# Memory rows and the bias table made in the S5 mixer's gated stage, the bias maps loaded in quarters

## The diff under test

The memory rows are loaded into `offs` and a new tile `rows2` when the S5 scan has ended, their statistics and norms are made by VectorE between the additions of blocks 0, 1 and their transposes stand in block 2. The last block's output products stay together. The bias table's product stands after block 0, its store in the gated stage. The eight loads of the bias maps are issued in four pairs, at four points between the last block's start and the fifth slot of keys and values.

```diff
@@ s5_tensor
         outs(0, 40)
+        pe.wait_ge(mix_loaded, 32)
+        nc.tensor.matmul(bank[7][0:16, :], rtab[:, :], rhot[:, :], start=True, stop=True).then_inc(bias_done, 1)
         gate(2, 44, 0)
         outs(1, 48, 1)
         gate(3, 52, 1)
-        outs(2, 56)
+        pe.wait_ge(o5l_ready, 3)
+        for c in range(4):
+            out_products_of(pe, claims, At(S5_SLOT + 56), c, c % 2)
+            if c == 1:
+                pe.wait_ge(rvec_ready, 1)
+                turn_groups(pe, 4, memory, 0, 4)
+        turn_groups(pe, 4, memory, 4, 8)
         pe.wait_ge(o5l_ready, 4)
-        for c in range(3):
+        for c in range(4):
             out_products_of(pe, claims, At(CKV_SLOT - 4), c, c % 2)
-        turn_groups(pe, 4, src, 0, 4)
-        out_products_of(pe, claims, At(CKV_SLOT - 4), 3, 1)
-        turn_groups(pe, 4, src, 4, 8)
@@ s5_scalar
-        split_to(62)
+        split_to(61)
+        turn_high(act, 4, 0, 4)
+        split_to(62)
         high_gated(3, 60)
-        split_to(65)
-        turn_high(act, 4, 0, 4)
-        split_to(66)
-        turn_high(act, 4, 4, 8)
+        split_to(63)
+        turn_high(act, 4, 4, 8)
+        split_to(66)
@@ s5_vector
         def add_outs(j, i, swap=0):
             for c in range(4):
                 split_to(i + c + LEAD)
                 add_out(dve, At(n + i), c, (c + swap) % 2)
+                if j < 2:
+                    nc.vector.bn_stats(mstats[:, j, c, :], memory[j][:, c * N:c * N + N])
+                elif c == 2:
+                    turn_low(dve, 4, 0, 4)
...
         low_gated(1)
+        memory_norm(dve, 0, mstats)
+        dve.wait_ge(bias_done, 1)
+        nc.vector.tensor_copy(rvec[:, :], bank[7][0:16, :]).then_inc(rvec_ready, 1)
...
         low_gated(2)
+        memory_norm(dve, 1, mstats)
...
-        for c in range(2):
+        for c in range(4):
             split_to(60 + c + LEAD)
+            if c == 0:
+                turn_low(dve, 4, 4, 8)
             add_out(dve, At(slot), c, c % 2)
             statistics(dve, acc, c)
-        split_low(dve, At(slot + 2 + LEAD))
-        dve.wait_ge(mem_loaded, 16)
-        memory_norm = rms_norm(4, src, src)
-        for tt in range(TT):
-            for c in range(4):
-                nc.vector.bn_stats(mstats[:, tt, c, :], src[:, tt, c * N:c * N + N])
-            memory_norm(dve, tt, mstats)
-        add_out(dve, At(slot), 2, 0)
-        turn_low(dve, 4, 0, 4)
-        split_low(dve, At(slot + 3 + LEAD))
-        add_out(dve, At(slot), 3, 1)
-        turn_low(dve, 4, 4, 8)
-        for c in range(2, 4):
-            statistics(dve, acc, c)
@@ memory_pool
-        pool.wait_ge(glu_read, 4)
-        pool.dma_start(src[:, :, :], a["mem"]...).then_inc(mem_loaded, 16)
+        pool.wait_ge(state_made, CHUNKS5)
+        for tt in range(TT):
+            pool.dma_start(memory[tt][:, :], rows[:, tt, :]).then_inc(mem_loaded, 16)
...
-        for q in range(0, P, COPIES):
-            for lo, keys, first in ((0, P, 255), (P, T, 127)):
-                rows = ...
-                pool.dma_start(toep[q:q + COPIES, :, lo:lo + keys], rows).then_inc(toep_loaded, 16)
+        load_maps((0,))
+        pool.wait_ge(slots_used, CKV_SLOT - 2)
+        load_maps((1,))
+        norm_powers(pool)
+        load_norm(pool, 6)
+        load_maps((2,))
+        pool.wait_ge(slots_used, CKV_SLOT + 4)
+        load_maps((3,))
+        norm_powers(pool)
         load_norm(pool, 7)
```

More of the change, by code:

```diff
@@ L364, in program @@
         jump5 = sb("jump5", [P, P], within=s)
-    with ExitStack() as s:
-        rvec = sb("rvec", [MIX_HEADS, N], within=s)
     YH = sb("YH", [P, 4, T], F32R)
@@ L457, in program @@
             toep = sb("toep", [P, 16, 384], within=s2)
-            rtab = sb("rtab", [48, 16], within=s2)
+            with ExitStack() as s3:
+                rows2 = sb("rows2", [P, D], within=s3)
+                rhot = sb("rhot", [48, N], within=s3)
+                rvec = sb("rvec", [MIX_HEADS, N], within=s3)
+                rtab = sb("rtab", [48, 16], within=s3)
             memk = sb("memk", [P, MEM_HEADS, T], within=s2)
@@ L470, in program @@
             knat = sb("knat", [P, TT, N], within=s2)
-            rhot = sb("rhot", [48, N], within=s2)
+    memory = (offs, rows2)
     with ExitStack() as s:
@@ L857, in turn_groups @@
                 ins = nc.tensor.transpose(bank[4 + q % 4][:, k * P:k * P + P],
-                                          source[:, tt, (c + k) * P:(c + k + 1) * P], ident)
+                                          rows_of(source, tt, slice((c + k) * P, (c + k + 1) * P)), ident)
             ins.then_inc(xt_done, 1)
@@ L949, in layer_norm, with rows_of @@
         return norm
+    def rows_of(x, tt, at):
+        return x[tt][:, at] if isinstance(x, tuple) else x[:, tt, at]
     def rms_norm(r, source, target):
@@ L962, in norm @@
                 if t == tt:
-                    nc.vector.scalar_tensor_tensor(target[:, tt, at], source[:, tt, at], powout[:, one], gain[:, at],
-                                                   ALU.mult, ALU.mult).then_inc(src_ready, 1)
+                    nc.vector.scalar_tensor_tensor(rows_of(target, tt, at), rows_of(source, tt, at), powout[:, one],
+                                                   gain[:, at], ALU.mult, ALU.mult).then_inc(src_ready, 1)
         return norm
@@ L2611, in low_gated @@
             nc.vector.tensor_tensor(YL[:, :, :], q5[:, :, :], YH[:, :, :].bitcast(F32), ALU.subtract).then_inc(o5l_ready, 1)
+        memory_norm = rms_norm(4, memory, memory)
         def add_outs(j, i, swap=0):
@@ L2623, in s5_vector @@
         gate(1)
+        dve.wait_ge(mem_loaded, 32)
         add_outs(0, 40)
         low_gated(1)
+        memory_norm(dve, 0, mstats)
+        dve.wait_ge(bias_done, 1)
+        nc.vector.tensor_copy(rvec[:, :], bank[7][0:16, :]).then_inc(rvec_ready, 1)
         split_to(50)
@@ L2758, in memory_tensor @@
                 products(pe, At(CKV_SLOT + 2 * s + j), 4, N, j, s == 0, s == 3, k0=4 * s)
-            if s == 1:
-                pe.wait_ge(mix_loaded, 64)
-                nc.tensor.matmul(bank[7][0:16, :], rtab[:, :], rhot[:, :], start=True, stop=True).then_inc(bias_done, 1)
         wait(pe, free[1], claims.claim(1))
@@ L2768, in memory_tensor @@
         ins.then_inc(kT_done, 1)
-        pe.wait_ge(rvec_ready, 1)
         turn_groups(pe, 5, src, 0, 4)
@@ L2800, in memory_vector @@
         split_low(dve, At(CKV_SLOT + 2 + LEAD))
-        dve.wait_ge(bias_done, 1)
-        nc.vector.tensor_copy(rvec[:, :], bank[7][0:16, :]).then_inc(rvec_ready, 1)
-        dve.wait_ge(xt_done, 40)
         for tt in range(TT):
@@ L2814, in memory_pool @@
     def memory_pool(pool):
-        pool.wait_ge(glu_read, 4)
-        pool.dma_start(src[:, :, :], a["mem"].rearrange("(t p) d -> p t d", p=P)).then_inc(mem_loaded, 16)
-        norm_powers(pool)
-        load_norm(pool, 5)
+        rows = a["mem"].rearrange("(t p) d -> p t d", p=P)
+        pool.wait_ge(state_made, CHUNKS5)
+        for tt in range(TT):
+            pool.dma_start(memory[tt][:, :], rows[:, tt, :]).then_inc(mem_loaded, 16)
         pool.dma_start(rtab[:, :], a["table"]).then_inc(mix_loaded, 16)
         pool.dma_start(rhot[:, :], a["hot"]).then_inc(mix_loaded, 16)
[L2821 to L2825, removed]
+        served_pool[0] += 1
+        power(pool, served_pool[0], 0, 1)
         pool.wait_ge(rvec_ready, 1)
@@ L2828, in memory_pool, with load_maps @@
                        rvec[:, :].unsqueeze(1).to_broadcast([MIX_HEADS, COPIES, N])).then_inc(rvec_stored, 16)
-        pool.wait_ge(rvec_stored, 16)
-        for q in range(0, P, COPIES):
-            for lo, keys, first in ((0, P, 255), (P, T, 127)):
-                rows = bass.AP(rvec_dram.tensor, first - q, [[MIX_HEADS * N - 1, COPIES], [N, MIX_HEADS], [1, keys]])
-                pool.dma_start(toep[q:q + COPIES, :, lo:lo + keys], rows).then_inc(toep_loaded, 16)
+        served_pool[0] += 1
+        power(pool, served_pool[0], 1, 2)
+        pool.wait_ge(xt_done, 40)
+        load_norm(pool, 5)
+        pool.dma_start(lrow[:, :, :], a["lambda"].rearrange("o r n -> (o r) n").partition_broadcast(P)).then_inc(mix_loaded, 16)
+        pool.dma_start(subg[:, :], a["subln"]).then_inc(mix_loaded, 16)
+        pool.wait_ge(rvec_stored, 16)
+        pool.wait_ge(o5l_ready, 4)
+        def load_maps(quarters):
+            for q in quarters:
+                for lo, keys, first in ((0, P, 255), (P, T, 127)):
+                    rows = bass.AP(rvec_dram.tensor, first - q * COPIES, [[MIX_HEADS * N - 1, COPIES], [N, MIX_HEADS], [1, keys]])
+                    pool.dma_start(toep[q * COPIES:q * COPIES + COPIES, :, lo:lo + keys], rows).then_inc(toep_loaded, 16)
+        load_maps((0,))
[7 more added lines that the diff above has]
+        norm_powers(pool)
         load_norm(pool, 7)
```

## The computation

```
# end of the S5 mixer (y: 256 x 2048)
out = (gelu(y) @ w_glu gated with z) @ w_out     # four blocks of 512 channels, "gate" and "outs"
h = layer_norm(ALPHA * h + out)
# second block
h1 = rms_norm(h, g_mix)                          # then projections and self-attention
s  = q.k * scale + rel_bias(table, dist)         # bias maps: 16 heads x 128 x 384 here
kv = rms_norm(mem, g_mem) @ w_ckv                # mem: 256 x 2048, keys and values of the memory
```

## Baseline

| what | value |
|---|---|
| median of 3 runs | 3685.05 us (3681.68 to 3688.2) |
| the profiled execution: its time, its span | 3683.98 us, 3682.3 us |
| TensorE busy, VectorE busy, ScalarE busy | 93%, 65%, 42% of the span |
| mean granted TensorE clock | 0.969 of full |
| last gate and its outputs | to about 2267 us of the span |
| last block of outputs, with the memory rows | 2267 to 2308 us |
| eight slots of the memory's keys and values | 2308 to 2356 us |
| start of the self-attention | from 2360 us |

### Its profile

One profiled execution on the slowest core, in us unless ns is written; L12 is line 12 of the kernel. 1 busy time (PEld: TensorE's weight loads), 2 busy tenths in 40 slices (PEclk: granted clock), 3 DMA queues, 4 the chain that ended last, 5 costly groups with the idle time before them and its releaser, 6 DMA issues.

```text
span 3682.3 us, 48677 instructions
## 1 busy us (share of the span) xinstructions
PE 3429.7 (93%) x18186; PEld 2937.3 (80%) x18186; DVE 2406.8 (65%) x3128; ACT 1539.8 (42%) x1857; POOL 229.1 (6%) x252
## 2 busy tenths in 40 slices
PE   7899999979999998888899999889998899999998
PEld 6788888868888777777799897788887788888886
DVE  5677777775555664555899966665556665655655
ACT  3344444433444343332576643333333344343442
POOL 0000000010000112000322100100001100000000
PEclk9899999989999999999899999999999999999999
DMA  5455555535444353332423245755665355555553
GB/s 217 170 195 208 203 204 206 193 138 192 172 180 178 142 201 115 137 125 92 149 94 114 104 169 186 219 218 214 231 228 185 143 199 183 191 184 182 189 187 125
DMA packets 89302, 640.82 MB, mean 174 GB/s; under 512 B 10192, under 2 KB 10272, under 8 KB 12256
## 3 DMA queue, kind: packets, MB, share of 16 engines
q1 hardware_dynamic: 83376, 605.07, 45.5%
q0 software_dynamic: 5808, 34.13, 2.8%
HBM read 635.93 MB, written 3.23 MB: 174 GB/s over the span
## 4 chain that ended last, share of the span: by engine, by line
PE 58%; issue 16%; DVE 14%; DVEq 5%; ACT 2%; DMA 2%; POOL 2%; ACTq 0%; POOLq 0%; SPq 0%
PE banks L717 16%; PE banks L718 16%; PE banks L719 16%; DVE WL L688 4%; DMA raw<-in_stream 2%; ACT WH L680 1%; DVE xc L1312 1%; POOL WL L700 1%; DVEq L2509 1%; DVEq L2499 1%; PE banks L734 1%; PE banks L735 1%; PE banks L736 1%; PE banks L1465 1%; PE banks L773 1%
## 5 line engine op out<-in xcount | busy, mean ns | idle before, releaser
L688 DVE TENSOR_TENSOR WL<-raw,WH 128x2048 fp32r<-128x2048 f32 (+2 forms) x565 | 1192.4, 2112 | 656.2 <-ACT WH L680 647.8
L680 ACT ACTIVATE WH<-raw 128x2048 fp32r<-128x2048 f32 (+2 forms) x575 | 1019.0, 1774 | 1064.9 <-DMA raw<-in_stream 497.8
L717 PE MATMUL banks<-WH,XH 128*128 128x512 f32 (+2 forms) x2784 | 1065.8, 383 | 36.6 <-DVE XL L875 11.9
L719 PE MATMUL banks<-WH,XL 128*128 128x512 f32 (+2 forms) x2784 | 1040.4, 374 | 0.0
L718 PE MATMUL banks<-WL,XH 128*128 128x512 f32 (+2 forms) x2784 | 1040.0, 374 | 0.0
L717 PEld LDWEIGHTS banks<-WH,XH 128*128 128x128 f32 x2784 | 532.5, 191 | 126.9 <-issue 35.3
L719 PEld LDWEIGHTS banks<-WH,XL 128*128 128x128 f32 x2784 | 531.0, 191 | 81.9
L718 PEld LDWEIGHTS banks<-WL,XH 128*128 128x128 f32 x2784 | 532.6, 191 | 78.9 <-issue 1.7
L717 PE MATMUL banks<-WH,YH 128*128 128x512 f32 x976 | 396.8, 407 | 14.4 <-DVE acc L815 10.0
L718 PE MATMUL banks<-WL,YH 128*128 128x512 f32 x976 | 390.9, 401 | 0.0
L719 PE MATMUL banks<-WH,YL 128*128 128x512 f32 x976 | 388.8, 398 | 0.0
(11 more groups left out here) (414 smaller groups left out, 3590.1 us busy)
## 6 DMA issues: line engine op xcount, KB each, us to landing
raw<-in_stream SPq DMA_DIRECT2D x571, 1024.0 KB, 4.8
gain<-in_gains POOLq DMA_DIRECT2D x9, 1024.0 KB, 5.2
arow<-acs_scratch POOLq DMA_DIRECT2D x8, 1024.0 KB, 5.1
offs<-in_ln_b POOLq DMA_DIRECT2D x4, 1024.0 KB, 7.8
acc<-in_x SPq DMA_DIRECT2D x2, 1024.0 KB, 7.2
raw<-in_stream SPq DMA_DIRECT2D x4, 512.0 KB, 6.1
src<-in_mem POOLq DMA_DIRECT2D x1, 2048.0 KB, 8.5
toep<-rvec_scratch POOLq DMA_DIRECT2D x4, 512.0 KB, 8.6
```

The lines of the kernel that those rows point to most:

```text
L680: nc.scalar.activation(WH[:, n.first % PARTS, at], raw[:, n.first % RAWS, at], ACT.Copy).then_inc(hi_ready, 1)
L688: nc.vector.tensor_tensor(WL[:, n.first % PARTS, at], raw[:, n.first % RAWS, at], WH[:, n.first % PARTS, at].bitcast(F32), ALU.subtract).t ...
L717: nc.tensor.matmul(out, xh[:, k0 + k, at], wh[:, k, lo:hi], start=start, stop=False)
L719: ins = nc.tensor.matmul(out, xl[:, k0 + k, at], wh[:, k, lo:hi], start=False, stop=stop)
```

## Timing with the edit

Change in run time: -0.39%.

The changed kernel takes 3673.67 us (median of 6 runs, 3664.47 to 3677.59) against 3686.62 us for the kernel before (6 runs, 3681.10 to 3692.47). The ratio is 0.9961 with a 95% interval of 0.9947 to 0.9975. A later set of runs on another occasion, 10 of the changed kernel and 13 of before, gave 0.9977 (0.9966 to 0.9988). The medians are 13 us apart in the first set and 8 us in the second, and one kernel's runs spread over 11 to 13 us within a set, so the size of the gain is known only to some 5 us.

The account below looks back on a forecast made before the run. TensorE was taken to bound the kernel, with only its idle and lower-clock stretches to win: 13 us in S5's last block and 9 us at the self-attention's start, so 3685 - 22 = 3663 us, range 3654 to 3675 us.

Parts of the forecast that it names:

- Moving the norm of the memory rows into the gated stage: Last block of S5: takes away 10.6 us of waits and about 4 us of slow clock, adds 1.5 us; net 13 us.
- The new wait for the last addition: Last block of S5: TensorE waits for the addition of the last output chunk to free its bank, some 1.5 us.
- The wait for the last gated low part: Last block of S5: TensorE's 2.51 us wait, counted among the 10.6 us of waits taken away.
- That VectorE has room for 10 us more work before the split slots run out: Blocks 0 and 1: VectorE gets about 10 us more work, judged to fit before the split slots run out.
- Loading the bias maps in quarters: Start of the self-attention: loads spread beside slots split well ahead should delay nothing; 9 of 11 us won.
- slots split ahead: Bias map loads: quarters stand beside slots split well ahead of TensorE, so they should delay nothing.
- The strongest way to the other side: Gated stage and memory's slots: added norm and map loads delay splits, TensorE waits, clock falls; near 3693 us; slower 0.03.

## Afterwards

### Why the prediction was right in direction and half in size

The forecast was 3663 us, 22 us less. Measured were 13 us less (3673.67), and 8 us less in the second set. The range that was stated, 3654 to 3675 us, holds the measured median with 1.3 us to spare. That is luck in part: one of its two terms failed, and the other gave more than was forecast. "The path" below is TensorE's time from the end of the S5 scan to the logits of the self-attention's second head; the forecast's 22 us all lie in it, and it got 11.6 us shorter (289.96 to 278.35), 7.2 us in a second trace of the changed kernel.

**Moving the norm of the memory rows into the gated stage, sized at 13 us: right up to the slots of the memory's keys and values, and more behind.** With that move alone (the store of the bias table and the loads of the bias maps put back at their old place), TensorE's path from the end of the scan to the first product of those slots was 12.9 us shorter, the waits of 4.59 and 3.48 us were gone, and the granted clock was 1.00 there instead of 0.97. The new wait for the last addition, sized at 1.5 us, was 1.42. The wait for the last gated low part did not go as was forecast: 0.95 of its 2.51 us stayed. The eight slots that follow were another 3.9 us shorter, which was not in the sum: they no longer begin at the lower clock, and the bias table's product has left them. In all the path was 16.0 us shorter.

**That VectorE has room for 10 us more work before the split slots run out: right.** The waits of 2 us in the gated stage vanish when the store is made small and VectorE's work is kept.

**Loading the bias maps in quarters, sized at 9 us gained since "the loads should delay nothing": this step failed.** The wait of 8.66 us at the start of the self-attention did shrink to 0.79, and the part from the transposes of the memory's keys to the logits of the second head was about 11 us shorter than before (54.87 us against 65.47; 59.20 in a second trace, with a lower clock). But the same traffic cost as much elsewhere. Against the kernel with the norm moved alone, the changed kernel took 10.8 us more from the end of the scan to the keys' slots and 5.0 us more in those slots. So 11 us were won at the self-attention and 16 us paid ahead of it: on the path, the spreading lost 4.3 us (8.7 by the second trace) instead of winning 9. Whether it also lost in the kernel's whole time is open. The kernel with the norm moved alone took 10 us less than before in its set, and the changed kernel 13 and 8 us less in two others.

**The main cause of the missing gain: the traffic for the bias maps was moved from a place where it delays the weight stream to places where it delays it as well.** Of 22 us that were forecast, 11.6 came on the path: some 3 more than forecast from the move, some 13 less from the spreading. Three parts account for 15.3 of the 15.8 us (10.8 and 5.0) that were paid ahead of the self-attention.

- The store of the bias table in 32 copies, 1 MB out of 16 partitions, was not in the sum at all. It was moved with the rest into the gated stage, lands after 12.4 us and keeps the DMA engines 0.96 busy at 98 GB/s. From 2184 to 2192 us the stream had no packet at all; its two slots landed after 15 us, and ScalarE waited 16.05 us for the first. With one copy of the table stored (32 KB, which gives other maps but leaves the loads as long) the wait is 6.05 us and the path 6.2 us shorter.
- The first two quarters stood in the last block, the first of them beside 2 MB of gain and offset. With these two taken out of the block, TensorE's wait in front of the keys' slots fell from 6.00 to 1.42 us and the path up to there by 4.1 us. The lower clock behind that wait (12 products in 5 us at 0.50, instead of 22 at 1.00) went as well, another 2.5 us in the keys' slots. That is 6.6 us.
- The two quarters in the keys' slots: the wait at their end is 3.65 us instead of the 1.18 us that it is without any quarter, 2.5 us. With all four quarters there it was 15.68 us.

**Why slots split ahead did not protect TensorE.** The forecast counted them as a reserve. The reserve is of weights, but the additions and evacuations that free TensorE's banks stand behind the splits in the programs of VectorE and ScalarE. When one split waits for its slot, TensorE waits for its banks with split slots ready. After the quarters in the last block the split waited 4.30 us, the addition came right behind it, and TensorE waited 6.00 us. The Trainium skill ("DMA: Bandwidth & Descriptors", "Issuing engines are not separate DMA queues") says that transfers started by different engines run on the same 16 DMA engines and interleave. The trace agrees on the engines that are shared, and while the maps are loaded it agrees on the rest: from 2283 to 2286 us GpSimd's queue has 75 packets and the stream's 69. Under the store it does not: from 2184 to 2192 us GpSimd's queue has 192 packets and the stream's none, with two of its slots asked for.

**The strongest way to the other side** was named as nearly this mechanism, splits delayed by the added norm and by the loads with two raw buffers, and judged too small. The norm delayed nothing. The loads did, and so did the store, which it did not name: the new waits cost the path 16 us where spreading the loads won 11, and took back 4.3 of the 16.0 us that the move had won. The end that it gave, 3693 us, slower than before, did not come.

**The end of the kernel.** In the profiled executions the changed kernel led by 11.6 us at the second head of the self-attention, and by 5.5 us at the last row of the output. Nothing there was changed. The lead shrank by 5.5 us by the last of the 16 heads, half of it at one place where the clock went down after a wait that both kernels have (below). The same clock losses can strike either kernel; that they make up the spread between runs is likely but not shown.

### What to carry to other kernels

A transfer that delays the stream at one place may delay it at the next one as well; here both the store and the loads did. Before it is moved, look at the new place for what stands behind the stream's splits in each engine's program (additions, evacuations), since a late slot blocks those at once, with split slots still in reserve. Look too at what clock TensorE starts with behind the new wait. And take every transfer of the moved group into the sum, a store in copies above all: here making it small shortened the path by 6.2 us, over half of the 11 us that spreading the loads won.

### What the hardware showed beyond that

- A store of 1 MB from 16 partitions, in rows of 2 KB, took 12.4 us with the DMA engines 0.96 busy at 98 GB/s; a load of 1 MB into 128 partitions took 4.8 us ahead of it. From 2184 to 2192 us the store had 192 packets at 96.2% of 16 engines, which is 0.64 us for each packet of 4 KB, and the stream had none. In the kernel before, the same store landed after 13.4 us, and the slot asked for behind it after 12.6. Whether the few partitions or the direction make it slow was not tried, nor why the stream had no turn beside it.
- The same wait is followed by a lower clock in one execution and not in another. In the self-attention, TensorE waits for the same copy of queries and keys, 2.77 us in the changed kernel and 2.73 us in the kernel before. Timelines of TensorE, the changed kernel and then the one before:

```profile
2642.36 1.65 PE L1471 MATMUL banks<-qk 128*128 128x128 f32 x4 [2.77 <-DVE qk L1538]
```

```profile
2652.71 0.92 PE L1465 MATMUL banks<-qk 128*128 128x128 f32 x4 [2.73 <-DVE qk L1532]
```

  The windows behind them, changed and before (length, busy PE, granted clock, DMA share, GB/s):

```profile
2644.00:2652.00 8.00, 8.00 (x37) 0.73 0.59 235
```

```profile
2653.00:2661.00 8.00, 8.00 (x48) 1.00 0.76 257
```

  With the clock at 0.73 of full, 37 products were under way in these 8 us instead of 48. The lead of the changed kernel fell by 2.8 us at this place, from 9.44 us at the end of the wait to 6.66 us twenty products later. The Trainium skill ("TensorE: Matmul & The Clock Gate", "Part 1: The HAM clock gate") says that the number of matmuls at the lower clock, counted from a kernel's start, varies between runs of the same kernel. These rows show the like in the middle of two kernels.
